# A decoder trunk's feed-forward: 80 of 88 gate/value tile pairs as seven block products, inner width in three parts

## The edit

In every layer the first two pairs stay as they were (stage "first"); the other 20 become seven products each, in Strassen's form as Winograd arranged it. Token halves, input halves and the gate and value tiles are the three pairs of blocks. A product takes one block of 128 x 512 weights and 260 tokens: 4 chunks x 3 terms, 12 matmuls. Four weight blocks are sums of loaded ones, and four token blocks are sums that are made once in a layer. VectorE makes the sums (the value's first half is overwritten in its load buffer by one of them). Products gather in three PSUM banks per pair; partial results are copied out by ScalarE and combined by VectorE. The last two products of a pair, P4 and P3, come after the first two of the next pair. The inner width is in three parts of 8, 8 and 6 tiles, and the loops of the up stages are written out.

```diff
-FA, FB = 12, 10
+PARTS = dict(a=(0, 8), b=(8, 8), c=(16, 6))
+LEAD = 2
...
-    STAGES += [(f"norm{_l}a", 1, 0), (f"up{_l}a", FA // 2, 4), (f"down{_l}a", 1, 8),
-               (f"up{_l}b", FB // 2, 4), (f"down{_l}b", 1, 8), (f"norm{_l}b", 1, 0)]
+    STAGES += [(f"norm{_l}a", 1, 0), (f"first{_l}", 1, 2 * LEAD)]
+    for _part, (_, _n) in PARTS.items():
+        STAGES += [(f"fast{_l}{_part}", _n - LEAD if _part == "a" else _n, 2), (f"down{_l}{_part}", 1, 8)]
+    STAGES += [(f"norm{_l}b", 1, 0)]
...
+BLOCK = dict(P1=0, P2=1, P5=2, P7=3, P6=4, P4=5, P3=6)
...
+                        if kind_of(stage) != "fast":
                             sp.wait_ge(*unit_mark("w_lo", stage, i, k))
-                            load(sp, *then)
+                        elif k == 0:
+                            sp.wait_ge(*at("t4", 1))
+                            sp.wait_ge(*at("g1_lo", 1))
+                        else:
+                            sp.wait_ge(*at("g2_lo", 1))
+                        load(sp, *then)
...
+            def group_hi(stage, p, g):
+                at = marks.here(stage, p)
+                src = w_raw[:, slot_of(stage, p, g // 2), :] if g != 3 else tsum
+                act.wait_ge(*(arrived(stage, p, 0) if g == 1 else at("t2", 1) if g == 3 else at("t4", 1)))
+                a, e = {1: (0, 2), 3: (2, 5), 2: (5, 7)}[g]
+                if g == 3 and p == 0:
+                    e = 4
+                C.activation(w_h[:, a * Q:e * Q], src[:, 0:(e - a) * Q], ACT.Copy).then_inc(S[f"g{g}_hi"], 1)
...
+            def fast(stage, n):
+                def snap(p, j, name):
+                    act.wait_ge(*marks.product(stage, p, name))
+                    if p >= 2:
+                        act.wait_ge(*marks.here(stage, p)({1: "c11", 2: "c12", 3: "c22"}[j], -1))
+                    C.activation(snaps[:, p % 2, j - 1], ps[:, 4 * (p % 2), 0:HALF], ACT.Copy).then_inc(S[f"snap{j}"], 1)
+                def silu_late(p):
+                    act.wait_ge(*marks.product(stage, p, "P4"))
+                    C.activation(sil[:, p % 2, HALF:T], ps[:, 4 * (p % 2), 0:HALF], ACT.Silu).then_inc(S["sil"], 1)
+                def h_hi(p):
+                    act.wait_ge(*marks.here(stage, p)("h_raw", 1))
+                    to = p + (LEAD if stage[-1] == "a" else 0)
+                    C.activation(h_h[:, to:to + 1, :], h_raw[:, p % 2:p % 2 + 1], ACT.Copy).then_inc(S["h_hi"], 1)
+                for p in range(n):
+                    at = marks.here(stage, p)
+                    if p:
+                        snap(p - 1, 3, "P7")
+                        group_hi(stage, p, 3)
+                    snap(p, 1, "P1")
+                    act.wait_ge(*marks.product(stage, p, "P2"))
+                    if p < n - 1:
+                        group_hi(stage, p + 1, 1)
+                    else:
+                        split_hi(act, "down" + stage[4:], 0, 0)
+                    if p:
+                        silu_late(p - 1)
+                    act.wait_ge(*at("c11", 1))
+                    act.wait_ge(*at("h_raw", -1))
+                    C.activation(sil[:, p % 2, 0:HALF], c11_t[:, p % 2], ACT.Silu).then_inc(S["sil0"], 1)
+                    if p:
+                        act.wait_ge(*marks.product(stage, p - 1, "P3"))
+                    group_hi(stage, p, 2)
+                    snap(p, 2, "P6")
+                    if p:
+                        h_hi(p - 1)
+                snap(n - 1, 3, "P7")
+                split_hi(act, "down" + stage[4:], 0, 1)
+                silu_late(n - 1)
+                h_hi(n - 1)
...
+            def pair_sums(stage, p):
+                at, n = marks.here(stage, p), slot_of(stage, p, 0)
+                dve.wait_ge(*arrived(stage, p, 0))
+                dve.wait_ge(*arrived(stage, p, 1))
+                if p:
+                    dve.wait_ge(*at("g3_lo", 0))
+                flat = w_raw[:].rearrange("p s m -> p (s m)")
+                ends = flat[:, n * SLOT:n * SLOT + 4 * Q].rearrange("p (a b) -> p a b", a=4)[:, 0:4:3]
+                shared = w_raw[:, n + 1, 0:Q].unsqueeze(1).broadcast_to([P, 2, Q])
+                V.tensor_tensor(tsum[:, 0:2 * Q].rearrange("p (a b) -> p a b", a=2), ends, shared, ALU.add
+                                ).then_inc(S["t13"], 1)
+                dve.wait_ge(*at("t13", 1))
+                V.tensor_tensor(tsum[:, 2 * Q:3 * Q], tsum[:, 0:Q], w_raw[:, n + 1, Q:2 * Q], ALU.add).then_inc(S["t2"], 1)
+            def whole_sum(stage, p):
+                n = slot_of(stage, p, 0)
+                dve.wait_ge(*marks.here(stage, p)("t2", 1))
+                V.tensor_tensor(w_raw[:, n + 1, 0:Q], tsum[:, 2 * Q:3 * Q], w_raw[:, n, Q:2 * Q], ALU.add
+                                ).then_inc(S["t4"], 1)
+            def group_lo(stage, p, g):
+                src = w_raw[:, slot_of(stage, p, g // 2), :] if g != 3 else tsum
+                dve.wait_ge(*marks.here(stage, p)(f"g{g}_hi", 1))
+                a, e = {1: (0, 2), 3: (2, 5), 2: (5, 7)}[g]
+                if g == 3 and p == 0:
+                    e = 4
+                V.tensor_tensor(w_l[:, a * Q:e * Q], src[:, 0:(e - a) * Q], w_h[:, a * Q:e * Q].bitcast(F32), ALU.subtract
+                                ).then_inc(S[f"g{g}_lo"], 1)
...
+            def first(stage):
+                at, then = marks.here(stage), "fast" + stage[5:] + "a"
+                top, low = slice(0, HALF), slice(HALF, T)
+                a11, a12, a21, a22 = x[:, 0:4, top], x[:, 4:8, top], x[:, 0:4, low], x[:, 4:8, low]
+                def row_sum(j, one, op, other):
+                    V.tensor_tensor(s_f[:, j - 1], one, other, op).then_inc(S["ss"], 1)
...
+            def fast(stage, n):
+                def late_up(p):
+                    dve.wait_ge(*marks.here(stage, p)("snap3", 1))
+                    V.tensor_tensor(up_t[:, p % 2, HALF:T], ps[:, 4 * (p % 2) + 2, 0:HALF], snaps[:, p % 2, 2], ALU.subtract
+                                    ).then_inc(S["c22"], 1)
+                def early_up(p):
+                    dve.wait_ge(*marks.product(stage, p, "P3"))
+                    dve.wait_ge(*marks.here(stage, p)("snap2", 1))
+                    V.tensor_tensor(up_t[:, p % 2, 0:HALF], ps[:, 4 * (p % 2) + 2, 0:HALF], snaps[:, p % 2, 1], ALU.subtract
+                                    ).then_inc(S["c12"], 1)
+                def hidden(p):
+                    at = marks.here(stage, p)
+                    for name in ("sil", "sil0", "c22", "c12"):
+                        dve.wait_ge(*at(name, 1))
+                    dve.wait_ge(*at("h_lo", -1))
+                    V.tensor_tensor(h_raw[:, p % 2], up_t[:, p % 2], sil[:, p % 2], ALU.mult).then_inc(S["h_raw"], 1)
+                def hidden_lo(p):
+                    to = p + (LEAD if stage[-1] == "a" else 0)
+                    dve.wait_ge(*marks.here(stage, p)("h_hi", 1))
+                    V.tensor_tensor(h_l[:, to:to + 1, :], h_raw[:, p % 2:p % 2 + 1], h_h[:, to:to + 1, :].bitcast(F32),
+                                    ALU.subtract).then_inc(S["h_lo"], 1)
+                for p in range(n):
+                    at = marks.here(stage, p)
+                    whole_sum(stage, p)
+                    if p:
+                        late_up(p - 1)
+                    if p >= 2:
+                        hidden_lo(p - 2)
+                    if p:
+                        group_lo(stage, p, 3)
+                    elif stage[-1] == "a":
+                        sum_lo("first" + stage[4:-1], 4, 4)
+                    dve.wait_ge(*at("snap1", 1))
+                    dve.wait_ge(*marks.product(stage, p, "P2"))
+                    if p >= 2:
+                        dve.wait_ge(*at("sil0", -1))
+                    V.tensor_tensor(c11_t[:, p % 2], ps[:, 4 * (p % 2) + 1, 0:HALF], snaps[:, p % 2, 0], ALU.add
+                                    ).then_inc(S["c11"], 1)
+                    if p < n - 1:
+                        pair_sums(stage, p + 1)
+                        group_lo(stage, p + 1, 1)
+                    else:
+                        split_lo(dve, "down" + stage[4:], 0, 0)
+                    if p:
+                        early_up(p - 1)
+                        hidden(p - 1)
+                    group_lo(stage, p, 2)
+                late_up(n - 1)
+                hidden_lo(n - 2)
+                split_lo(dve, "down" + stage[4:], 0, 1)
+                early_up(n - 1)
+                hidden(n - 1)
+                hidden_lo(n - 1)
...
+            def fast(stage, n):
+                top, low = slice(0, HALF), slice(HALF, T)
+                rows = dict(P1=(x_h[:, 0:4, top], x_l[:, 0:4, top]), P2=(x_h[:, 4:8, top], x_l[:, 4:8, top]),
+                            P4=(x_h[:, 4:8, low], x_l[:, 4:8, low]),
+                            **{name: (s_h[j], s_l[j]) for j, name in enumerate(("P5", "P6", "P7", "P3"))})
+                def product(p, name, bank, fresh):
+                    hi, lo = rows[name]
```

(218 more changed lines are left out.)

138 lines of the change are left out of this document (71 added, 67 removed).

## The program it belongs to

```python
D_MODEL, DEPTH = 1024, 4
FFN_DIM = -(-8 * D_MODEL // (3 * 256)) * 256     # 2816

def swiglu(x, w_in, w_out):
    a, u = jnp.split(x @ w_in, 2, axis=-1)
    return (jax.nn.silu(a) * u) @ w_out
...
        xp = deepnorm_residual(xp, swiglu(xp, ffn_w_in[i], ffn_w_out[i]), ln_g[i, 1], ln_b[i, 1])
        xs = deepnorm_residual(xs, swiglu(xs, ffn_w_in[i], ffn_w_out[i]), ln_g[i, 1], ln_b[i, 1])
```

## Baseline

| what | before |
|---|---|
| measured, median of 3 | 3237.12 us (3236.03 to 3237.59) |
| profiled execution, span | 3234.2 us |
| TensorE busy | 3090.1 us (96%) |
| VectorE busy | 1547.7 us (48%) |
| ScalarE busy | 1030.0 us (32%) |
| TensorE's share of the chain that ended last | 90%, of which the tile products of line 488: 73% |
| loads of the first feed-forward matrix | 176 of 512 KB, 3.7 us to land (median) |

### One profiled run, no edit

One profiled execution on the slowest core, in us unless ns is written; L12 is line 12 of the kernel. 1 busy time (PEld: TensorE's weight loads), 2 busy tenths in 40 slices (PEclk: granted clock), 3 DMA queues, 4 the chain that ended last, 5 costly groups with the idle time before them and its releaser, 6 DMA issues.

```text
span 3234.2 us, 55487 instructions
## 1 busy us (share of the span) xinstructions
PE 3090.1 (96%) x23615; PEld 2917.0 (90%) x23615; DVE 1547.7 (48%) x2394; ACT 1030.0 (32%) x1437; POOL 209.3 (6%) x342
## 2 busy tenths in 40 slices
PE   8999998999996999998898899999999999899998
PEld 7898896999996999997798799999989989699998
DVE  4555555432347332357886443234554555633234
ACT  3333332431224322233343143122523333332222
POOL 0111101000000000001002000000021011000000
PEclk9999998999997999999998999999999999899999
DMA  6344334232321332322223323232344443323231
GB/s 149 134 128 159 128 115 137 72 111 73 95 74 49 91 106 78 101 62 65 55 71 104 106 72 108 75 94 82 95 157 130 138 134 115 114 85 110 73 99 52
DMA packets 492390, 323.16 MB, mean 100 GB/s; under 512 B 29211, under 2 KB 468763, under 8 KB 492186
## 3 DMA queue, kind: packets, MB, share of 16 engines
q1 hardware_dynamic: 465394, 230.14, 25.1%
q0 software_dynamic: 26800, 90.18, 7.9%
HBM read 275.90 MB, written 44.82 MB: 99 GB/s over the span
## 4 chain that ended last, share of the span: by engine, by line
PE 90%; DVE 6%; ACT 3%; issue 2%; DMA 0%; POOL 0%; DVEq 0%; SPq 0%; ACTq 0%; POOLq 0%
PE ps L488 73%; PE ps L1950 2%; PE ps L538 2%; PE ps L539 2%; PE ps L540 2%; PE ps L519 2%; PE ps L2082 2%; DVE wf L1866 1%; PE ps L2072 1%; ACT w_h L459 1%; DVE wf L1914 1%; PE ps L2486 1%; PE ps L2419 0%; PE ps L2191 0%; PE ps L2073 0%
## 5 line engine op out<-in xcount | busy, mean ns | idle before, releaser
L488 PE MATMUL ps<-x_h,w_h 128*128 128x260 f32 x4576 | 934.3, 285 | 9.7 <-DVE w_l L465 7.5
L488 PE MATMUL ps<-x_h,w_l 128*128 128x260 f32 x4576 | 924.0, 284 | 0.0
L465 DVE TENSOR_TENSOR w_l<-w_raw,w_h 128x1024 fp32r<-128x1024 f32 (+3 forms) x440 | 527.9, 1200 | 824.8 <-ACT w_h L459 824.1
L488 PE MATMUL ps<-x_l,w_h 128*128 128x260 f32 x4576 | 922.4, 283 | 0.0
L459 ACT ACTIVATE w_h<-w_raw 128x1024 fp32r<-128x1024 f32 (+3 forms) x440 | 456.0, 1037 | 904.4 <-PE ps L488 874.3
L488 PEld LDWEIGHTS ps<-x_h,w_h 128*128 128x128 f32 x4576 | 708.5, 189 | 32.3 <-issue 23.7
L488 PEld LDWEIGHTS ps<-x_h,w_l 128*128 128x128 f32 x4576 | 707.5, 189 | 0.0
L488 PEld LDWEIGHTS ps<-x_l,w_h 128*128 128x128 f32 x4576 | 706.5, 189 | 0.0
L488 PE MATMUL ps<-rr,w_h 128*128 128x260 f32 x3968 | 639.1, 283 | 2.2 <-DVE w_l L465 1.1
L488 PEld LDWEIGHTS ps<-rr,w_h 128*128 128x128 f32 x3968 | 543.4, 188 | 4.1 <-issue 3.0
L488 PE MATMUL ps<-rr,w_l 128*128 128x260 f32 x1984 | 399.4, 283 | 0.0
(11 more groups left out here) (293 smaller groups left out, 2780.3 us busy)
## 6 DMA issues: line engine op xcount, KB each, us to landing
w_raw<-in_ffn_w_in SPq DMA_DIRECT2D x176, 512.0 KB, 3.7
w_raw<-in_ret_w_in SPq DMA_DIRECT2D x96, 512.0 KB, 3.9
out<-wf POOLq DMA_DIRECT2D x72, 512.0 KB, 3.3
wf<-in_state_ret POOLq DMA_DIRECT2D x64, 512.0 KB, 5.8
w_raw<-in_ffn_w_out SPq DMA_DIRECT2D x32, 768.0 KB, 4.9
w_raw<-in_ffn_w_out SPq DMA_DIRECT2D x32, 640.0 KB, 4.6
w_raw<-in_ret_w_out SPq DMA_DIRECT2D x64, 256.0 KB, 2.9
w_raw<-in_dsa_w_in SPq DMA_DIRECT2D x27, 512.0 KB, 3.8
```

The costliest lines, as they stand in the source:

```text
L465: V.tensor_tensor(whole(stage, k, w_l[:, n % 2, 0:m]), landed(stage, k, n, m), whole(stage, k, w_h[:, n % 2, 0:m].bitcast(F32)), ALU.subtr ...
L488: mm = M.matmul(ps[:, 2 * (n % 2) + b, 0:HALF], lhs[:, c, :], rhs[:, c, cols], start=(c == 0 and term == 0), stop=(c == cs - 1 and term == 2))
```

## Expected

The prediction took TensorE alone to bound the kernel where the change acts. Its terms summed as 3237 - 115 + 12 + 6 + 4 = 3144 us; it took 3142 us, range 3124 to 3172.

## On the chip

Faster: a run takes 3.3% less time than it did.

The kernel takes 3132.30 us (median of four, 3125.44 to 3135.43) against 3236.99 us before: 104.7 us less, ratio 0.9673 with a 95% interval of 0.9659 to 0.9686.

A forecast was written before the change was run, and what follows sets the result against it.

The forecast's parts named there:

- The main cause: Gate/value pairs in up stages: TensorE alone bounds them; 84 matmuls replace 96, 1.44 us less a pair, 115 us over 80.
- the new matmuls run at the pitch of the old: Pairs of seven products: 84 matmuls of the same kind at 120 ns each, 10.08 us a pair against 11.53.
- The allowance for VectorE: In each pair: VectorE needs about 9.5 of 10.08 us, nearly full; 0.15 us a pair allowed, 12 us.
- The warning about the loads: In each pair: the next pair's load lands just as it is wanted; shares the 0.15 us a pair allowed.
- the one about VectorE's busy time: In each pair: VectorE's added sums, low parts and combinations take about 9.5 of 10.08 us, so it is nearly full.
- The stalls at the ends: At the end of each of twelve parts: P4 waits for a copy of P7's bank, about 0.5 us, 6 us together.
- 4 us aside for the first stage, the token sums and the third down stage: In each layer: the first stage, four token sums and third down stage may cost 1 us, 4 us together.

## Looking back

### Why the prediction was nearly right, and which terms were off

The forecast was 3142 us, 95 us less than before; measured were 3132.3 us, 104.7 us less. The mechanism was right; the terms of the sum were mis-sized in both directions and partly cancelled, so the small miss is in part luck.

- **The main cause was named rightly.** TensorE set the pace of a gate/value pair before and sets it after, and a pair has 84 matmuls in place of 96. A pair went from 11.53 to 10.03 us, and over 80 pairs that is 120 us. The proof is the run with the product P5 computed twice, which puts the 12 matmuls back and leaves all else: 11.51 us a pair and 3240.5 us in all, by its ratio of 1.0017 just above the kernel before.
- **That the new matmuls run at the pitch of the old held, to 0.7 ns.** 84 matmuls in 10.03 us are 119.4 ns each, at a granted clock of 1.00; 96 in 11.53 were 120.1. The prediction took 120 for both and so had 115 us for this term; the 0.7 ns over 6720 matmuls are the other 5 us. No run shows where they come from. An estimate after the Trainium skill, "TensorE: Matmul & The Clock Gate", section "Back-to-back issue gap", is 260 / 2.4 + 2.5 = 110.8 ns for an isolated matmul at 2.4 GHz. The stream measured here, with a weight load for every matmul, is slower than that, and its pitch is what the sum needs.
- **The allowance for VectorE was the mis-sized step.** The prediction added the shown durations to 9.5 us a pair, called VectorE nearly full, and set 0.15 us a pair, 12 us in all, aside for waits on it. VectorE is busy 8.93 us of the 10.03, and after the first pair of a part TensorE never waits for it: the 12 us came to nothing. Shown durations overlap: an operation of 1024 columns shows 1.22 us and the next starts 1.13 us after it. The Trainium skill, "Perfetto Trace Analysis", section "Optimizing Scalar/DVE Operations", says that part of a profiled latency overlaps with the next instruction; the trace agrees, with 0.09 us an operation. One more operation of 260 columns in each pair left the time at 3132.6 us.
- **The warning about the loads held, the one about VectorE's busy time did not.** The prediction said that the load of the next pair lands just as it is wanted. It lands a little later (VectorE waited 27.4 us for loads in the kernel), but TensorE had its weights ahead and lost nothing. With one more operation of 1024 columns between the landing of a load and the release of the next, the kernel took 3185.5 us, 53 us more, and TensorE waited 41.5 us for low parts. VectorE's own work was still below a pair's time, 9.96 of 10.03 us where it was read; the loop from one load to the next had become 10.96.
- **The stalls at the ends were larger than said.** The prediction set 0.5 us for each of 12 ends, 6 us. They cost 0.74 us each, 8.9 us; with six matmuls of the down stage put into them the kernel took 3124.9 us.
- **The stall in the first pair of a layer was not named.** P7 waits there for ScalarE's copy of a PSUM bank and loses 1.34 us, 5.4 us over four layers. The prediction had set 4 us aside for the first stage, the token sums and the third down stage, without saying what would wait. The token sums do stand in the chain that makes the copy late (the low part of the last one comes before the pair's first combination), so the term was near for part of its reason; the third down stage costs at most 0.2 us a layer. With P5 computed twice, which gives the copy 1.4 us more time, this stall is gone.

So the account is 120 us from the shorter pairs, less 8.9 and 5.4 us of stalls and 1.9 us of smaller steps in the first pair of each part, 103.8 us. In the traces the stages that were changed got 103.4 us shorter. The measured times differ by 104.7, and the 1.3 us between are less than the spread of the executions, 10 us.

### What to carry to other kernels

Where one engine is busy throughout a stretch at an even pitch, work taken off it comes back at that pitch, as long as everything else that repeats with the period stays shorter than it. That holds for the work of every other engine, which is the sum of the steps between the starts of operations and not of their shown durations. It holds as well for every loop that runs through a load: here 0.34 us more of VectorE's time a pair, put where a load was under way, cost nothing, and 1.15 us more inside the loop from one load to the next cost 53 us, though VectorE still had idle time. The losses of such a pipeline then sit where it starts and drains. At its ends the first work of the stage that follows filled them here.

### What the runs showed of the hardware that had not been expected

The pairs repeat to 0.05 us in the trace, yet four executions of the change lie 10 us apart. Their mean granted clocks differ, and the shorter time went with the higher clock: 3125.4 us at 0.974, 3129.5 at 0.972, 3135.1 at 0.971. The traces point away from the stages that were changed. In the fast stages the clock is 1.00, and the feed-forward stages take the same time in all four layers of a trace to 0.1 us. What is left of the span is 1759.5 us in the trace before, 1762.1 after, 1756.2 with P5 computed twice and 1759.1 with the ends filled, though the code outside the feed-forward is the same in the last three. Each is one execution of its kernel, and what sets the clock there was not tested.
